# Bias table layouts in 21 pieces, issued by SyncE behind the weight loads of two projections

## The diff under test

ScalarE issues no layout any more. In projection 0, SyncE issues one of the eight parts of `table_a` behind the second load of each pair. In projection 1 it issues one of thirteen parts of `table_b` behind each of the first thirteen loads: twelve of two heads each (2 x 128 rows of 1536 bytes), then the 18 meta columns of all heads (24 x 128 rows of 72 bytes). The wait for the bias lines in DRAM moves ahead of the first load of projection 0. The loops over the pairs are written out.

```diff
+            def lay_out_a0(c):
+                R, W = GEO["prompt"]
+                src = line_a_dram[0, 0:1, PAD_A + (R - 1) * 3 * W - c:][0]
+                src = bass.AP(src.tensor, src.offset, [[LEN_A, 3 * NA], [-3 * W, R], [1, WIN]])
+                dst = table_a[0].rearrange("k h (r c) j -> (k h) r c j", c=W)[:, :, c, :]
+                sp.dma_start(dst, src).then_inc(table_a_out[0], 16)
+
+            def lay_out_b(i):
+                k, h0, n, k0, n0, off = i // 4, i % 4 * 2, 2, MK, WIN, LEN_BM + P - 1
+                if i == 12:
+                    k, h0, n, k0, n0, off = 0, 0, 3 * NA, 0, MK, P - 1
+                src = line_b_dram[k, h0:h0 + 1, off:][0]
+                src = bass.AP(src.tensor, src.offset, [[LEN_B, n], [-1, P], [1, n0]])
+                dst = table_b[:, :, :, k0:k0 + n0].rearrange("k h p c -> (k h) p c")
+                sp.dma_start(dst[k * NA + h0:k * NA + h0 + n], src).then_inc(table_b_out, 16)
+
             def weight_loads(g):
-                def load(it, kind, i):
+                if g == 0:
+                    sp.wait_ge(line_out, 16 * 7)
+                for it in range(1, 9):
+                    kind, i = ("q", it) if it < 4 else ("kv", it - 4) if it < 8 else ("kvb", 0)
+                    if g == 0 and it == 8:
+                        norm_first(1)
                     for slot in range(2):
                         sp.wait_ge(w_lo, 18 * g + it * 2 + slot - 1)
                         weight_load(kind, slot, i)
-
-                with sp.Fori(1, 4) as i:
-                    load(i, "q", i)
-                with sp.Fori(0, 4) as i:
-                    load(i + 4, "kv", i)
-                if g == 0:
-                    sp.wait_ge(line_out, 16 * 7)
-                    norm_first(1)
-                load(8, "kvb", 0)
+                        if g == 0 and slot == 1:
+                            lay_out_a0(it - 1)
+                        if g == 1 and 2 * it + slot - 2 < 13:
+                            lay_out_b(2 * it + slot - 2)
...
                 if h == 8:
-                    sp.wait_ge(table_b_out, 16 * 2)
+                    sp.wait_ge(table_b_out, 16 * 13)
...
-            def lay_out_b():
-
-                for k0, n, off in ((0, MK, P - 1), (MK, WIN, LEN_BM + P - 1)):
-                    src = line_b_dram[0, 0:1, off:][0]
-                    src = bass.AP(src.tensor, src.offset, [[LEN_B, 3 * NA], [-1, P], [1, n]])
-                    dst = table_b[:, :, :, k0:k0 + n].rearrange("k h p c -> (k h) p c")
-                    act.dma_start(dst, src).then_inc(table_b_out, 16)
...
-                    if isinstance(it, int) and it == 0 and g < 2:
-
-                        with nc.allow_non_contiguous_dma("runs of bias lines"):
-                            if g == 0:
-                                act.wait_ge(line_out, 16 * 7)
-                                lay_out_a(0)
-                            else:
-                                lay_out_b()
```

## The computation

```python
h = _rmsnorm(x, norm1_g)
proj = h @ w_in
qa, ka, va, qb, kb, vb = jnp.split(proj, SPLITS, axis=-1)
...
oa = _neighbourhood_attn(qa, ka, va, rpb_a)      # s_win = q.k * scale + bias[None]
ob = _windowed_gqa(qb, kb, vb, t5_table, sink_b) # s_band = q.k * scale + bias_band
mix = jnp.concatenate([_rmsnorm(oa, outn_a_g), _rmsnorm(ob, outn_b_g)], axis=-1)
x = x + mix @ w_out
h = _rmsnorm(x, norm2_g)
x = x + (jax.nn.silu(h @ w_gate) * (h @ w_up)) @ w_down
```

## The kernel as it stood

| | |
|---|---|
| time, median of 3 runs | 2138.01 us (2136.73 to 2138.19) |
| profiled execution | 2139.15 us, span 2136.9 us |
| TensorE matmul busy | 1944.0 us, 91% of the span |
| ScalarE busy | 667.5 us, 31% |
| queue of SyncE (q1) | 137760 packets, 124.84 MB, 19.2% of 16 transfer engines |
| queue of ScalarE (q10) | 9336 packets, 9.66 MB, 1.6% of 16 transfer engines |
| landing of the last small load of the bias lines | 2.23 us after its issue |

### Its profile

The page is one execution under the profiler, slowest core; times in us unless marked ns, Lnnn a source line. Parts: engine busy times, 40 slices in busy tenths (PEclk is TensorE's granted clock), DMA queues, the critical chain, the costliest instruction groups (busy, mean ns, idle before and its releaser), DMA issues.

```text
span 2136.9 us, 28118 instructions
## 1 busy us (share of the span) xinstructions
PE 1944.0 (91%) x9991; PEld 1629.7 (76%) x9991; DVE 1054.3 (49%) x1800; ACT 667.5 (31%) x1373; POOL 514.5 (24%) x469
## 2 busy tenths in 40 slices
PE   4896896999599677799799999999999999999998
PEld 3695676999577567588488888888888888888887
DVE  3565456777455655555633343334444333433346
ACT  3354245778434554333511111111111111111110
POOL 1331233644233543321111111111111211111110
PEclk9998998999699888799899999999999999999999
DMA  3432621334322242500111001100000110011002
GB/s 101 157 109 60 154 76 62 107 105 113 111 75 85 87 132 61 189 1 0 30 32 48 30 29 32 37 29 29 29 29 29 31 47 29 29 32 37 29 10 118
DMA packets 147167, 135.40 MB, mean 63 GB/s; under 512 B 11585, under 2 KB 133937, under 8 KB 147097
## 3 DMA queue, kind: packets, MB, share of 16 engines
q1 hardware_dynamic: 137760, 124.84, 19.2%
q10 hardware_dynamic: 9336, 9.66, 1.6%
HBM read 122.36 MB, written 20.98 MB: 67 GB/s over the span
## 4 chain that ended last, share of the span: by engine, by line
PE 74%; issue 8%; POOL 5%; DVE 4%; ACT 4%; DMA 2%; SPq 1%; ACTq 1%; POOLq 1%; DVEq 0%
PE bank L364 21%; PE bank L365 21%; PE bank L366 21%; PE bank L1667 3%; PE bank L1646 2%; POOL wl L846 1%; PE bank L1639 1%; PE bank L1592 1%; PE bank L1640 1%; DMA wraw<-in_w_in 1%; POOL msl L948 1%; DVE h2l L1507 1%; PE bank L1678 1%; DVE y L1518 1%; PE bank L1642 1%
## 5 line engine op out<-in xcount | busy, mean ns | idle before, releaser
L1518 DVE TENSOR_TENSOR y<-bank,y 128x512 f32<-128x512 f32 x528 | 359.4, 692 | 307.2 <-PE bank L366 307.2
L364 PE MATMUL bank<-h2h,gh 128*128 128x512 f32 x528 | 208.3, 395 | 7.3 <-DVE h2h L1509 5.5
L364 PE MATMUL bank<-h2h,uh 128*128 128x512 f32 x528 | 206.8, 392 | 2.5 <-POOL ul L968 2.5
L364 PE MATMUL bank<-hth,wh 128*128 128x512 f32 (+2 forms) x512 | 201.2, 393 | 8.6 <-POOLq L359 6.7
L364 PE MATMUL bank<-dh,acth 128*128 128x512 f32 x528 | 206.0, 390 | 2.6 <-issue 2.6
L846 POOL TENSOR_TENSOR wl<-wraw,wh 128x1024 fp32r<-128x1024 f32 x54 | 131.8, 2446 | 313.3 <-ACT wh L1028 313.3
L365 PE MATMUL bank<-h2l,uh 128*128 128x512 f32 x528 | 206.5, 391 | 0.0
L366 PE MATMUL bank<-h2h,ul 128*128 128x512 f32 x528 | 206.4, 391 | 0.0
L365 PE MATMUL bank<-dl,acth 128*128 128x512 f32 x528 | 206.1, 390 | 0.0
L366 PE MATMUL bank<-dh,actl 128*128 128x512 f32 x528 | 206.1, 390 | 0.0
L365 PE MATMUL bank<-h2l,gh 128*128 128x512 f32 x528 | 206.0, 390 | 0.0
(11 more groups left out here) (213 smaller groups left out, 4013.6 us busy)
## 6 DMA issues: line engine op xcount, KB each, us to landing
wraw<-in_w_in SPq DMA_DIRECT2D x54, 512.0 KB, 4.0
graw<-in_w_gate SPq DMA_DIRECT2D x22, 512.0 KB, 3.9
uraw<-in_w_up SPq DMA_DIRECT2D x22, 512.0 KB, 3.8
draw<-in_w_down SPq DMA_DIRECT2D x22, 512.0 KB, 3.4
bias_rows<-table_a SPq DMA_DIRECT2D x36, 192.0 KB, 3.3
out<-y SPq DMA_DIRECT2D x12, 512.0 KB, 2.7
bias<-table_b SPq DMA_DIRECT2D x28, 201.0 KB, 3.3
table_a<-line_a_dram ACTq DMA_DIRECT2D x8, 576.0 KB
```

The lines of the kernel that those rows point to most:

```text
L364: pe.matmul(out, lhs[0], rhs[0], start=start, stop=False, skip_group_check=True)
L1518: dve.tensor_tensor(yt, down_bank(t, half)[:, :], yt, ALU.add).then_inc(y_add, 1)
```

## Expected

TensorE was taken to set the pace in the first two projections, one weight slot every 6.40 us. Terms: 49 - 6 - 15 - 3 + 2 = 27 us slower than 2138, so 2165 us, range 2130 to 2184.

## Timing with the edit

Run time went up by 0.95%.

The changed kernel takes 2157.74 us (median of 4 runs, 2155.14 to 2161.59), the kernel before beside it 2137.37 us (median of 4). The ratio is 1.0095, 95% interval 1.008 to 1.0111: 20 us slower. The profiled execution took 2156.25 us.

A forecast was written before the change was run, and what follows sets the result against it.

The forecast's parts named there:

- Two engines for two blocks: Second table's wide pieces, first two projections: two outer blocks run on two engines, 129 packets or 8.6 us on each.
- The price of a slot: Weight slots with a wide piece: next load queues behind it, so a slot takes 10.5 us, not 6.4.
- 49 - 6 = 43 us: Loss over the twelve wide pieces: 12 x 4.1 = 49 us, less some 6 us of lead from the double buffer.
- What is removed: First two projections: both TensorE waits go, about 15 us, with some 3 us more for matmuls at half clock.
- two idle stretches of TensorE: 7.48 us in the first projection during ScalarE's issue, 7.27 us in the second behind a late weight load; both go.
- some 3 us of half clock: Matmuls at half clock after the two TensorE waits; some 3 us, claimed to go with them.
- 2 us lost at the start: Start: the first load newly waits until the bias lines have landed, costing about 2 us.
- The strongest way to the other side: Second table's pieces spread over all engines, 1.1 us an engine, loads in time: 2122 us; chance of faster 0.17.

## Looking back

### Why the prediction was right, and where its terms were off

The forecast was 2165 us, slower, because the second table's pieces would run on two transfer engines and hold the weight loads back. The time was 2157.74 us, and that is the cause.

**Two engines for two blocks: right.** The forecast took from the kernel before that an issue with 24 outer blocks had 12 closing packets (packets beyond its rows), one an engine, and concluded that two blocks would have two engines. Over the whole program the packets rose by 12, which is what two closing packets for each wide piece make. While a piece of two blocks runs, the transfer engines are busy by a tenth; with pieces of four heads, four blocks, it is two tenths. Cut by rows into 24 blocks, with the number of pieces, their places and, within a row of each head, their bytes kept, the kernel took 2118.44 us, 0.9911 of the kernel before instead of 1.0095. That difference, 0.0184 of the time or some 39 us (42 us by the medians), is the price of two engines a piece and the main cause of the loss. With pieces of four heads a step from one load to the next took 10.26 us, as with two, but only half as many were needed, and the kernel, at 2139.59 us, was level with the one before.

By the Trainium skill (DMA: Bandwidth & Descriptors, "Why a DMA increments its semaphore by 16 and not by 1") the engines are the largest number up to 16 that divides the slowest dimension of both sides; 12 for 24, 2 for 2 and 4 for 4 agree with the packets counted here. The same section says that such a transfer takes the lowest-numbered engines. No row here names an engine, but the pieces queue behind each other as they would on the same two.

**The price of a slot: right.** The forecast was 10.5 us, 8.6 for the piece and 1.9 for the load on the same engines, against 6.4 of TensorE. Measured were 10.25 us in most steps and 10.41 us on average over ten. The forecast for all twelve pieces was 49 - 6 = 43 us; projection 1 took 160.7 us, and 119.3 us with the pieces spread: 41.4 us. What the forecast did not have is that SyncE is itself held in its issues, for 5.83 + 4.33 us of a step. No run separates that hold from the two busy engines; by the forecast's estimates the packets on the two engines fill the step without it.

**What is removed: too small by 6 us in the traces, which is most of the 7 us between forecast and time.** The forecast counted two idle stretches of TensorE, 7.48 and 7.27 us, some 3 us of half clock behind them, and 2 us lost at the start, where the first load waits for the bias lines: a net gain of 16 us. Measured were 9.9 us in projection 0, by which projection 1 starts earlier, and 131.1 - 119.3 = 11.8 us in projection 1 with the pieces spread: 21.7 us. As whole programs, the kernel with spread pieces and the kernel before differ by 21.6 us by their medians, and by 19 us by the recorded ratio.

- The wait for the bias lines cost less than 2 us: the first load of the loop was issued at 46.46 us instead of 45.65.
- In projection 1 the issue had cost TensorE time as well, which was put at nothing: ScalarE was in it for 4.64 us, and from 222 to 226 us TensorE was busy for only 1.84 of 4 us.
- The slow clock behind the two idle stretches cost about 4 us, not 3. In projection 1 it is 2.4 us: 491 recorded matmuls were 120.92 us busy, against 118.50 with the pieces spread. In projection 0, the time from a product with `head_mean` ahead of ScalarE's issue (at 60.58 us, in the changed kernel at 59.76) to the start of projection 1 fell from 136.1 to 127.0 us, and without the 7.48 us of idling 1.6 us of that are left. After the first idle stretch the mean granted clock stood at 0.55 of full speed from 70 to 76 us and at 0.88 to 82 us; about the second it stood at 0.71 and then at 0.65 up to 254 us. These means mix the two levels of the clock, 1.2 and 2.4 GHz, with matmuls of 0.63 and of 0.39 us.
- The remaining 0.8 us, net of the later first load, is not the change's doing. The changed kernel was ahead by that much before ScalarE would have issued, since the trace of before has matmuls of 0.63 us from 53.3 to 56.8 us where the changed one has 0.39. The kernel with pieces of four heads, whose projection 0 is that of the changed kernel, has such matmuls there too, and starts projection 1 at 188.68 us instead of 186.78.

In the traces projection 1 starts 9.9 us earlier and lasts 160.7 - 131.1 = 29.6 us longer; the attention begins 19.6 us later, and the runs differ by 20.4 us. The two profiled spans differ by 17.1 us only. Between the loads of the feed-forward part, the trace of before has a step of 50.93 us where the other has 48.09 us. In the step ahead of it, as long in both (37.5 us), the mean granted clock was 0.83 in the trace of before and 0.91 in the other, with 83 against 94 recorded matmuls; what was not done there was done in the next step. The change does not touch that stretch, and why the clock differed there is open.

**The strongest way to the other side** was named as pieces that spread over all engines, with 2122 us. The kernel did not do that, but made to do it, on twelve engines, it took 2118.44 us. With the first table's pieces alone on SyncE, which have 24 blocks, and the second table left on ScalarE, it took 2129.72 us, 0.996 of the time before (0.9945 to 0.9975).

### What to carry to other kernels

Before a big transfer is cut into pieces, look at the outermost dimension that each piece keeps: cut along an inner one, so that the outer still divides over many engines. Count the packets that close an issue in the trace to see how many engines it had. A piece on few engines costs little bandwidth on average, and yet delays every later load of that queue, because a load needs all of its engines: here one landed 15.6 us after its issue, some 7 us after its burst on the free engines was over. The mean share of the transfer engines, lower here in the slower kernel (0.32 against 0.41), does not show it.

### What the runs showed of the hardware

SyncE itself was held while two engines had a backlog: the issue of a 512 KB load took 5.83 us and that of a piece 4.33 us, against 0.37 and 0.74 us when the same pieces were spread. Twice the bytes on twice the engines took the same step, 10.26 us against 10.25. With its loads late, TensorE also had a lower mean granted clock in projection 1, 0.90 against 0.97: 491 recorded matmuls show as 134.08 us busy instead of 118.50. So the stall looks on the page like a busy engine, 91% of the span before and after.
